# Gate products of a linear recurrence on four 64x64 quarters of the matmul array, with one gate's halves swapped and swapped back

**Trace summary.** The page is one execution under the profiler, slowest core; times in us unless marked ns, Lnnn a source line. Parts: engine busy times, 40 slices in busy tenths (PEclk is TensorE's granted clock), DMA queues, the critical chain, the costliest instruction groups (busy, mean ns, idle before and its releaser), DMA issues.

```text
span 2102.8 us, 30088 instructions
## 1 busy us (share of the span) xinstructions
PE 2085.5 (99%) x10831; PEld 1769.8 (84%) x10831; DVE 1246.8 (59%) x1583; ACT 1064.6 (51%) x1559; POOL 40.4 (2%) x81
## 2 busy tenths in 40 slices
PE   8999999999999999999999999999999999999998
PEld 7888888888888888888888888888888888888886
DVE  6788666556655655655545666566546546645654
ACT  6588555435534544554444444455435434534554
POOL 3010000000000000000000000000000000000000
PEclk9999999999999999999999999999999999999999
DMA  8544655666666666665665554656665666566664
GB/s 261 172 140 153 204 178 185 201 192 190 190 191 191 188 193 186 190 192 188 188 192 180 161 162 150 205 173 197 192 194 181 199 192 189 184 197 188 194 193 144
DMA packets 297679, 390.97 MB, mean 186 GB/s; under 512 B 12240, under 2 KB 205424, under 8 KB 297456
## 3 DMA queue, kind: packets, MB, share of 16 engines
q1 hardware_dynamic: 296512, 385.98, 58.9%
q0 software_dynamic: 944, 3.70, 0.6%
q10 hardware_dynamic: 128, 0.03, 0.0%
HBM read 387.53 MB, written 2.12 MB: 185 GB/s over the span
## 4 chain that ended last, share of the span: by engine, by line
PE 96%; ACT 2%; DVE 1%; DMA 0%; issue 0%; SPq 0%; ACTq 0%; DVEq 0%
PE psum L398 48%; PE psum L423 15%; PE psum L425 15%; PE psum L424 15%; PE psum L457 1%; ACT w_split L370 0%; DMA h<-in_x_dram 0%; PE psum L1194 0%; PE psum L1236 0%; PE psum L1222 0%; DVE w_split L377 0%; PE psum L1193 0%; PE psum L984 0%; PE psum L1042 0%; ACT mix L1059 0%
## 5 line engine op out<-in xcount | busy, mean ns | idle before, releaser
L377 DVE TENSOR_TENSOR w_split<-raw,w_split 128x1024 fp32r<-128x1024 f32 x728 | 885.1, 1226 | 739.0 <-ACT w_split L370 738.5
L370 ACT ACTIVATE w_split<-raw 128x1024 fp32r<-128x1024 f32 x728 | 764.3, 1058 | 829.4 <-PE psum L425 487.9
L398 PE MATMUL psum<-hg_op,w_split 128*128 128x512 f32 (+1 forms) x6016 | 1068.5, 338 | 0.0
L398 PEld LDWEIGHTS psum<-hg_op,w_split 128*128 128x128 f32 x6016 | 917.7, 189 | 136.1 <-issue 2.9
L423 PE MATMUL psum<-w_split,ff_op 128*128 128x512 f32 x1264 | 493.5, 390 | 0.5 <-DVE w_split L377 0.5
L425 PE MATMUL psum<-w_split,ff_op 128*128 128x512 f32 x1264 | 491.9, 389 | 0.0
L424 PE MATMUL psum<-w_split,ff_op 128*128 128x512 f32 x1264 | 491.8, 389 | 0.0
L425 PEld LDWEIGHTS psum<-w_split,ff_op 128*128 128x128 f32 x1264 | 237.2, 188 | 49.5
L423 PEld LDWEIGHTS psum<-w_split,ff_op 128*128 128x128 f32 x1264 | 237.3, 188 | 49.4 <-DVE w_split L377 1.1
L424 PEld LDWEIGHTS psum<-w_split,ff_op 128*128 128x128 f32 x1264 | 237.3, 188 | 48.8
L438 ACT ACTIVATE cross<-psum 128x256 f32<-128x256 f32 x188 | 66.1, 380 | 55.6 <-PE psum L398 55.5
(11 more groups left out here) (153 smaller groups left out, 607.2 us busy)
## 6 DMA issues: line engine op xcount, KB each, us to landing
raw<-in_w_up_dram SPq DMA_DIRECT2D x256, 512.0 KB, 3.8
raw<-in_w_down_dram SPq DMA_DIRECT2D x256, 512.0 KB, 4.5
raw<-in_odd_w_in_dram SPq DMA_DIRECT2D x96, 512.0 KB, 3.8
raw<-in_even_w_in_dram SPq DMA_DIRECT2D x56, 512.0 KB, 4.2
raw<-in_even_w_out_dram SPq DMA_DIRECT2D x32, 512.0 KB, 4.2
raw<-in_odd_w_out_dram SPq DMA_DIRECT2D x32, 512.0 KB, 3.7
early_r<-rel_dram POOLq DMA_DIRECT2D x4, 512.0 KB, 6.1
out_dram<-mix SPq DMA_DIRECT2D x4, 512.0 KB, 3.1
```

The lines of the kernel that those rows point to most:

```text
L370: act.activation(w_hi[:, slot], raw[:, rs], ACT.Copy).then_inc(hi_done, 1)
L377: dve.tensor_tensor(w_lo[:, slot], raw[:, rs], w_hi[:, slot].bitcast(F32), ALU.subtract).then_inc(lo_done, 1)
L398: ins = nc.tensor.matmul(o, l, r, start=(k == 0 and n == 0), stop=(k == KT - 1 and n == 1), skip_group_check=True)
```

**Old kernel.**

- median of 3 runs: 2103.67 us (2103.54 to 2105.02)
- profiled execution, its own time: 2104.5 us
- its span in the trace: 2102.8 us
- busy in the span: TensorE matmul: 2085.5 us (99%)
- VectorE (DVE): 1246.8 us (59%)
- ScalarE (ACT): 1064.6 us (51%)
- GpSimd (POOL): 40.4 us (2%)
- mean granted TensorE clock: 0.999 of full speed

**Task.**

```python
xh = xc.reshape(B, S, LRU_BLOCKS, LRU_BLOCK_DIM)          # 16 blocks of 64
r = sigmoid(einsum('bshi,hij->bshj', xh, gate_a_w).reshape(B, S, C) + gate_a_b)
i = sigmoid(einsum('bshi,hij->bshj', xh, gate_x_w).reshape(B, S, C) + gate_x_b)
log_a = -LRU_C * r * softplus(-lru_lambda)
a = exp(log_a)
u = sqrt(-expm1(2.0 * log_a)) * (i * xc)
h[t] = a[t] * h[t - 1] + u[t]
y = gelu(gb) * h
...
mix = concatenate([y_a, y_b]) @ w_out
```

**Change tried.** The two gates' products of one tile and the two blocks of it now lie on four different quarters of the array. The recurrence gate (n = 0) stays on the diagonal and goes to bank 4; the input gate (n = 1) has its output on the other half of the partitions and goes to bank 5. ACT's sigmoid of the input gate is split in two activations of 64 partitions, each reading one half and writing the other. Their bias is needed with swapped halves, so DVE makes a swapped copy of it once.

```diff
+        bx_swapped = sb("bx_swapped", [P, NL])
...
         def lru_par_dve(dve):
             dve.wait_ge(par_pe, 3)
+            for e in range(2):
+                dve.tensor_copy(bx_swapped[64 * e:64 * e + 64], psum[64 * (1 - e):64 * (1 - e) + 64, 5, C_BX:C_BX + NL])
             dve.tensor_copy(pcol[:, 1, 0:8 * NL], psum[:, 5, 0:8 * NL]).then_inc(par_done, 1)
...
-            for e in range(2):
+            for t in range(2):
                 for n in range(2):
-                    for t in range(2):
-                        d = slice(64 * (e ^ t), 64 * (e ^ t) + 64)
-                        ins = nc.tensor.matmul(psum[d, 4 + t, n * S:(n + 1) * S], gate_w[d, n, 2 * m + t, d], xc[d, m % 2, t],
+                    for e in range(2):
+                        d, to = slice(64 * e, 64 * e + 64), slice(64 * (e ^ n), 64 * (e ^ n) + 64)
+                        ins = nc.tensor.matmul(psum[to, 4 + n, t * S:(t + 1) * S], gate_w[d, n, 2 * m + t, d], xc[d, m % 2, t],
                                                start=True, stop=True)
             ins.then_inc(lru_gate, 2)
...
             for t in range(2):
                 ct = 2 * m + t
-                for n, (dst, bc) in enumerate(((gi, C_BX), (gr, C_BA))):
-                    act.activation(dst[:, t], psum[:, 4 + t, (1 - n) * S:(2 - n) * S], ACT.Sigmoid,
-                                   bias=pcol[:, 1, bc + ct:bc + ct + 1]).then_inc(lru_act, 1)
+                cols = slice(t * S, (t + 1) * S)
+                for e in range(2):
+                    at, to = slice(64 * e, 64 * e + 64), slice(64 * (1 - e), 64 * (1 - e) + 64)
+                    ins = act.activation(gi[to, t], psum[at, 5, cols], ACT.Sigmoid, bias=bx_swapped[at, ct:ct + 1])
+                ins.then_inc(lru_act, 1)
+                act.activation(gr[:, t], psum[:, 4, cols], ACT.Sigmoid,
+                               bias=pcol[:, 1, C_BA + ct:C_BA + ct + 1]).then_inc(lru_act, 1)
```

**Forecast.** TensorE (99% busy) was taken to bound the kernel, sharing the path with ACT around the gates. Delays of 0.78, about 0.5 in all after the second group, none at the third and 0.78 gave about +1.3 us: 2105.0 us, range 2102.5 to 2107.2.

**Outcome.** Change in run time: +0.19%.

The change makes the kernel slightly slower: 2108.20 us median (2105.73 to 2111.31) against 2104.05 us for the kernel before. The ratio is 1.0019 with a 95% interval of 1.0012 to 1.0026, which is 2.5 to 5.5 us.

A forecast was written before the change was run, and what follows sets the result against it.

The forecast's parts named there:

- Gain of the products: TensorE's gate products: four quarters side by side instead of two save about 0.86 us a group, 3.4 us in all.
- Cost of two more sigmoids: ACT at the gates: two more activations a group at 0.39 us each cost 0.78 us, 3.1 us in all.
- Path of the delay: Gate groups: first 0.78 us later, second keeps about 0.5, third cancels, fourth another 0.78; sum about +1.3 us.
- The way to the other side: Gates: lead of three pieces absorbs ACT's delays, TensorE keeps its 3.4 us, giving 2100.3 us; chance of faster 0.03.

**Why the prediction was right in its course and wrong in its size.**

The main cause of the loss is ACT: splitting the input gate's sigmoid makes a group's sigmoids 2.92 us long instead of 1.57, and ACT sets the pace in this stage. With full-width sigmoids on the same new products (the swap back left out) the kernel took 2102.61 us, ratio 0.9993 (0.9984 to 1.0002), against 1.0019 (1.0012 to 1.0026) with the change. With the sigmoid split and the old products it took 2108.56 us, ratio 1.0018 (1.0008 to 1.0027).

**The forecast: slower by 1.3 us, to 2105.0 us, with a range of 2102.5 to 2107.2, and 0.90 that it stays within 0.2%.** The direction held. The measured 2108.20 us lies outside the range, 4.15 us above the kernel before. That this is still within 0.2% (0.19%) is luck: the interval, 0.12 to 0.26%, reaches beyond it.

**Gain of the products: 0.86 us a group if four quarters run side by side.** Right: a group of products went from 1.95 to 1.09 us. The Trainium skill ("TensorE: Matmul & The Clock Gate", section "Part 3: Packing small matmuls") says that matmuls on different tiles of the array run concurrently; the trace agrees, here for fp32 products in four tiles of 64x64.

**Cost of two more sigmoids: 0.78 us a group.** This is the step that failed. It took the mean of a row of four overlapping activations (1.57 / 4 = 0.39 us) for the two added ones, and left the other four as they were. But one activation lasts 0.47 us, and in that row it starts 0.37 us after the one before: an overlap of 0.1 us, which in these traces is lost each time the first partition read or written changes. In the changed order it changes at every step, so all six stand end to end: +1.35 us. Splitting the halves without any swap, on the old products, gave 2.79 us a group; putting the same six activations in an order that keeps partitions together gave 2.53. The Trainium skill ("ScalarE: Activation LUTs", section "What ACT_TABLE_LOAD costs") has back-to-back activations overlap by about 93 ns; the trace agrees where the partitions stay (0.1 us), and not where they change (none). The warning stood in the profile of before: a pair of half-width activations of other work, one on the lower and one on the upper half, took 1.21 us at 0.59 each, end to end, while three full-width ones at 0.60 each took 1.57, with overlap.

**Path of the delay: at the first group the sigmoids hold up TensorE, at the second the products gain but GpSimd has only 0.2 us of slack, at the third ACT waits for the products, at the fourth all lies on ACT.** Right at each. With 1.35 us in place of 0.78 and the rest as predicted, the delay after each group is: first +1.35; second 1.35 - 0.86 + 1.35 - 0.2 of slack at GpSimd, so +1.64; third -0.86 + 1.35 more, so +2.13; fourth +1.35 more, so +3.48 us. Measured from the first product to the weight split behind the fourth group: +3.49 us in the trace (87.23 us against 83.74). The same sum gives the two kernels that undo one side: the split halves on the old products, 4.68 us against 4.67 in the trace; full-width sigmoids on the new products, -1.72 against -1.56. It is too low for the same six activations in the other order (0.96 us more a group): 1.92 us against 2.64. It leaves out that there the activation behind the group loses its overlap as well (it starts 2.55 us after the group's first sigmoid, 1.44 before the change, so 1.11 us later and not 0.96); that covers a part of the difference, and the rest is not explained.

**The way to the other side: ACT's delays absorbed by the lead of three pieces, while TensorE keeps its 3.4 us.** This did not happen. TensorE's free time went into waits, 2.70 us instead of 0.49 at the first group and 2.35 us instead of none after the fourth.

**Not in the prediction: the clock.** After that 2.35 us wait TensorE ran at half clock for some 3 us, and the rows of 12 transposes sum to 2.8 us (0.87 + 1.92) instead of 1.6. With both long waits filled by idle products the clock stayed at 1.00, but the same weight split came at 87.15 us, not 87.23, and TensorE's last product at 1979.09 us, not 1979.26 (1975.68 in the kernel before). So the half clock is not the main cause: at most 0.2 us of the loss in these traces. In the changed kernel the chain that ended last does run over the slow transposes; with the waits filled it runs over ACT and DVE and is almost as long.

**What stays open.** The median is 4.15 us up and the trace explains 3.5; the interval, 2.5 to 5.5 us, holds both. From the first product of the gates to the end of the span the trace shows only 2.9 us: the program's last store took 4.0 us from its issue to the end of the span, and 4.7 in the kernel before. In the traces of the experiments it took 4.0 us in all but one (4.8 without the swap back), and why is not shown. The execution that was traced, at 2105.73 us, was also the fastest of the changed kernel's 14, and its groups began 1.67 us early. Of 14 executions, three with a mean granted clock of 0.999 took 2105.93 to 2107.54 us and three with 0.996 took 2109.55 to 2111.31, so more half clock may add to the median in some; no trace of such an execution was taken.

**What to carry to other kernels.**

Price an added instruction by its start-to-start distance in the order in which it will stand, and price its neighbours anew: a mean over a row of like instructions holds their overlap, which the added one may break for all of them. When work is moved from the busiest engine to another, look in that stage for the engine whose rows have no gaps; a saving for TensorE that ACT pays for with more is a loss even where TensorE is 99% busy over the program. If halves must be handled apart, put the activations on the same partitions next to each other (2.53 us instead of 2.92 for the same six).

**What was not expected of the hardware.**

- In these traces two activations of 256 columns overlapped by about 0.1 us (0.37 us from start to start at 0.47 us each) only if the second started at the same partition for reading and writing; full width followed by the lower half still overlapped (0.38 us), lower followed by upper did not (0.48 us).
- A wait of 2.35 us after otherwise dense work was followed by half clock (0.50 in three stretches of 1 us), while one of 2.70 us in the same execution, at the first group, was not (1.00 from 120 to 130 us). Shorter waits after the fourth group were followed by it too: 1.91 us with the halves split on the old products, 1.95 us with the other order of the six. The length of the wait alone does not decide it.
- Three microseconds of TensorE at 0.50 cost almost nothing here: between the changed kernel and the three with one or both waits filled, the last product of the program moved by less than 0.2 us (1979.09 to 1979.26 us). With the clock at 1.00 TensorE waited for ACT and DVE instead, whose chain was almost as long.
